# A hybrid decoder block on eight cores: first weight block in two halves, transfers reordered, a cast and table loads moved

## The edit

It sends block 0 as two halves and multiplies by halves, issues it after the third quarter of x, and reorders the other first transfers (`ca` behind x, constants in two parts, rotary tables and x by the landing of weight blocks, `cb` behind the copies of the ring). Stage 3 issues three casts and `first_main` the fourth. `first_main` loads log tables at two places ahead and squares chunk 1 later. The parameter arithmetic of ScalarE and VectorE goes behind the first norm. In `ffn`, VectorE does the fourth rotation of q ahead of two scans.

```
-PREFIX_CASTS = (0, 2, 3, 4)
+PREFIX_CASTS = (0, 2, 3, 3)
...
-            sync.dma_start(out=ca, in_=ca_d).then_inc(sems["l_ca"], 16)
             for i in range(4):
                 part = slice(2 * i * T, (2 * i + 2) * T)
                 sync.dma_start(out=xbuf[0][:, part], in_=x_d[0][:, part]).then_inc(sems[f"l_h{i}"], 16)
+            sync.dma_start(out=ca, in_=ca_d).then_inc(sems["l_ca"], 16)
+            sync.dma_start(out=stage[:, 0:1024], in_=cs_d[:, 0:1024]).then_inc(sems["l_cs"], 16)
+
+            q.wait_ge("l_s0", 16)
             load_rotary(0)
-            sync.dma_start(out=stage, in_=cs_d).then_inc(sems["l_cs"], 16)
-
             q.wait_ge("l_s1", 16)
             load_x(1)
             load_rotary(1)
+            q.wait_ge("l_s2", 16)
+            sync.dma_start(out=stage[:, 1024:1664], in_=cs_d[:, 1024:1664]).then_inc(sems["l_cs2"], 16)
             load_x(2)
-            sync.dma_start(out=cb, in_=cb_d).then_inc(sems["l_cb"], 16)
             load_x(3)
 
             def keep(s):
                 q.wait_ge(f"l_s{s}", 16)
+                if s == 0:
+                    q.wait_ge("l_half", 16)
                 sync.dma_start(out=scr[FIRST[s]], in_=wring[:, s, :]).then_inc(sems[f"l_c{FIRST[s]}"], 16)
 
             for s in range(3):
                 keep(s)
+            sync.dma_start(out=cb, in_=cb_d).then_inc(sems["l_cb"], 16)
...
+            def first_xa():
+
+                for half in range(2):
+                    q.wait_ge("l_s0" if half else "l_half", 16)
+                    w3 = v3(wring[:, 0, :], 8)
+                    for j in range(4):
+                        for c in range(4 * half, 4 * half + 4):
+                            q.wait_ge("d_h", c + 1)
+                            ins = pe.matmul(psum(("xa", 0, j)), lhsT=w3[:, c, j * 128:(j + 1) * 128], rhs=h1(0)[:, c, :],
+                                            start=(c == 0), stop=(c == 7))
+                        if half:
+                            ins.then_inc(sems["pe_xa"], 1)
...
@@ ScalarE, first_main
                 gr_tanh(st, 0)
+                tables(LN)
                 value(st, 2)
...
                 gr_tanh(st, 1)
-                ret_square(st, 1)
+                tables(LN)
                 value(st, 3)
                 qk(st, 2)
+                ret_square(st, 1)
...
@@ ScalarE, start
+            for c in range(8):
+                square("n1", 0, c)
+            norm("n1", 0)
             q.wait_ge("l_ca", 16)
             tables(LN)
             a.activation(out=nsp, in_=lam, func=AF.Exp, scale=-1.0).then_inc(sems["a_sp"], 1)
...
-            for c in range(8):
-                square("n1", 0, c)
-            norm("n1", 0)
...
@@ VectorE, ffn
                     rope("q", nx, 2)
+                    rope("q", nx, 3)
                     scan(nx, 0)
                     scan(nx, 1)
-                    rope("q", nx, 3)
...
@@ VectorE, start
+            for c in range(8):
+                apply_h("n1", 0, c)
             v.tensor_scalar(out=hbr, in0=br, scalar1=0.5, scalar2=None, op0=ALU.mult).then_inc(sems["d_par"], 1)
...
-            for c in range(8):
-                apply_h("n1", 0, c)
...
@@ GpSimd, first_main
                 rope("q", st, 2)
+                cast(1)
                 decayed_k(st, 1)
...
@@ GpSimd, start
-            q.wait_ge("l_h3", 16)
+            q.wait_ge("l_h2", 16)
...
-            for s in range(3):
+            p.dma_start(out=wring[:, 0, 0:2048], in_=wblk[FIRST[0]][:, 0:2048]).then_inc(sems["l_half"], 16)
+            p.dma_start(out=wring[:, 0, 2048:4096], in_=wblk[FIRST[0]][:, 2048:4096]).then_inc(sems["l_s0"], 16)
+            for s in (1, 2):
                 first(s)
```

More of the change, by code:

```diff
@@ L551, in build_nc @@
              + ["p_cst", "p_h", "p_sq", "p_xcb", "p_um", "p_hs", "p_ya", "p_rope", "p_kdc", "p_st", "p_yb", "p_m", "p_hid"]
-             + ["l_xa0", "l_xa1", "l_xb0", "l_xb1", "l_xc0", "l_xc1", "l_h0", "l_h1", "l_h2", "l_h3", "l_ya", "l_yb", "l_ca", "l_cb", "l_cs", "s_oa", "s_ob"]
+             + ["l_xa0", "l_xa1", "l_xb0", "l_xb1", "l_xc0", "l_xc1", "l_h0", "l_h1", "l_h2", "l_h3", "l_ya", "l_yb", "l_half", "l_ca", "l_cb", "l_cs", "l_cs2", "s_oa", "s_ob"]
              + [f"l_w{i}" for i in range(5)] + [f"l_s{i}" for i in range(5)] + [f"l_c{b}" for b in range(30)])
@@ L797, in do @@
                     stat(kind, st, i)
+                elif kind == "xa" and st == 0:
+                    if i == 0:
+                        first_xa()
                 elif kind in ("xa", "ga", "sa", "sb"):
@@ L1760, in prefix @@
                         gated_in(st - 1, j)
+                if st == 0:
+                    q.wait_ge("l_cs2", 16)
+                    p.tensor_copy(out=ident, in_=stage[:, 1024:1152]).then_inc(sems["p_cst"], 1)
+                    p.tensor_copy(out=maskbd, in_=stage[:, 1152:1664]).then_inc(sems["p_cst"], 1)
                 q.wait_ge(*x_in(st + 2, 0))
@@ L1893, in _ @@
             p.tensor_copy(out=wibd, in_=stage[:, 512:1024]).then_inc(sems["p_cst"], 1)
-            p.tensor_copy(out=ident, in_=stage[:, 1024:1152]).then_inc(sems["p_cst"], 1)
-            p.tensor_copy(out=maskbd, in_=stage[:, 1152:1664]).then_inc(sems["p_cst"], 1)
             for st in range(NST):
```

## What the kernel has to compute

```
h  = rmsnorm(x, norm1_g)
xa, ga, q, k, v, gr, sa, sb = split(h @ w_in)
ya = gelu(ga) * rg_lru(conv4(xa))
q, k = rotary(q), rotary(k) * HEAD_DIM ** -0.5
yb = silu(gr) * headnorm(chunkwise_retention(q, k, v))
m  = sigmoid(sa) * (ya @ w_branch_a) + sigmoid(sb) * (yb @ w_branch_b)
x  = x + m @ w_out
x  = x + square(relu(rmsnorm(x, norm2_g) @ w_ff1)) @ w_ff2
return rmsnorm(x, norm_f_g)
```

## The kernel as it stood

| | us |
|---|---|
| time, median of 3 | 1115.71 |
| lowest, highest | 1114.96, 1116.17 |
| profiled execution: time, span | 1112.67, 1111.1 |
| spans of the eight cores | 1105.8 to 1111.1 |

### Profiler output for the unedited kernel

The page is one execution under the profiler, slowest core; times in us unless marked ns, Lnnn a source line. Parts: engine busy times, 40 slices in busy tenths (PEclk is TensorE's granted clock), DMA queues, the critical chain, the costliest instruction groups (busy, mean ns, idle before and its releaser), DMA issues.

```text
span 1111.1 us, 16152 instructions; the slowest of 8 cores (1105.8 to 1111.1 us)
## 1 busy us (share of the span) xinstructions
PE 1021.5 (92%) x5093; PEld 460.9 (41%) x5093; DVE 518.7 (47%) x748; ACT 495.5 (45%) x787; POOL 458.5 (41%) x469
## 2 busy tenths in 40 slices
PE   2888897879999999999998999999989999979995
PEld 0333333334443445444443454444434544424442
DVE  2779896654656314236564142365551423320002
ACT  2688884485445433334455242344553423233101
POOL 2242255436349744024388431152785310326300
PEclk9989999899999999999999999999999999989998
DMA  8999988335969984486566844755668446757631
GB/s 184 254 259 190 152 152 133 124 115 152 184 139 158 153 200 116 152 278 157 133 135 113 204 123 149 268 168 114 139 127 186 117 156 224 119 100 160 152 76 76
DMA packets 23746, 174.75 MB, mean 157 GB/s; under 512 B 2768, under 2 KB 2896, under 8 KB 4432
## 3 DMA queue, kind: packets, MB, share of 16 engines
q0 software_dynamic: 8832, 73.93, 40.2%
q1 hardware_dynamic: 13680, 91.40, 23.6%
q10 hardware_dynamic: 1152, 8.39, 1.8%
HBM read 229.28 MB, written 27.26 MB: 231 GB/s over the span
## 4 chain that ended last, share of the span: by engine, by line
PE 68%; DVE 8%; issue 8%; POOL 6%; ACT 5%; DMA 4%; DVEq 0%; SPq 0%; ACTq 0%; POOLq 0%
PE psF L791 20%; PE psF L778 14%; PE psP L659 11%; PE psP L668 6%; PE psF L769 4%; PE psF L659 3%; PE psX L761 3%; DMA sb_wring<-scr 2%; PE psY L761 2%; DVE sb_R L1341 2%; ACT L836 1%; POOL sb_R L1675 1%; PE psS L649 1%; POOL sb_hid L1753 1%; DVE sb_h L1291 1%
## 5 line engine op out<-in xcount | busy, mean ns | idle before, releaser
L778 PE MATMUL psF<-sb_h,sb_wring 128*128 128x512 bf16 x1024 | 237.2, 384 | 6.9 <-DVE sb_h L1291 3.9
L791 PE MATMUL psF<-sb_hid,sb_wring 128*128 128x512 bf16 x1024 | 231.8, 380 | 0.0
L1753 POOL TENSOR_TENSOR sb_hid<-sb_rl 128x512 bf16<-128x512 f32 x128 | 137.7, 1078 | 144.7 <-ACT sb_rl L1078 144.6
L659 PE MATMUL psP<-sb_h,sb_wring 128*128 128x512 bf16 x624 | 156.2, 391 | 25.9 <-DVE sb_h L1291 10.2
L668 PE MATMUL psP<-sb_wring,sb_h 128*128 128x512 bf16 x592 | 143.7, 387 | 15.1 <-DVE sb_sgr L1368 6.9
L778 PEld LDWEIGHTS psF<-sb_h,sb_wring 128*128 128x128 bf16 x1024 | 100.5, 99 | 134.4 <-issue 18.0
L1078 ACT ACTIVATE sb_rl<-psF 128x512 f32<-128x512 f32 x128 | 76.0, 596 | 159.9 <-PE psF L778 131.5
L791 PEld LDWEIGHTS psF<-sb_hid,sb_wring 128*128 128x128 bf16 x1024 | 97.6, 98 | 110.9
L1455 DVE TENSOR_TENSOR sb_x<-psF,sb_x 128x512 f32<-128x512 f32 x64 | 44.1, 690 | 170.0 <-PE psF L791 146.3
L659 PEld LDWEIGHTS psP<-sb_h,sb_wring 128*128 128x128 bf16 x624 | 61.6, 99 | 109.5 <-issue 44.6
L668 PEld LDWEIGHTS psP<-sb_wring,sb_h 128*128 128x128 bf16 x592 | 57.4, 99 | 87.3 <-issue 23.8
(11 more groups left out here) (189 smaller groups left out, 1314.5 us busy)
## 6 DMA issues: line engine op xcount, KB each, us to landing
sb_wring<-scr SPq DMA_DIRECT2D x67, 1024.0 KB, 6.6
sb_wring<-wblk POOLq DMA_DIRECT2D x53, 1024.0 KB, 10.0
scr<-wblk POOLq DMA_DIRECT2D x13, 1024.0 KB, 18.0
sb_x<-xt SPq DMA_DIRECT2D x10, 1024.0 KB, 14.1
outT<-sb_x ACTq DMA_DIRECT2D x8, 1024.0 KB, 5.4
scr<-sb_wring SPq DMA_DIRECT2D x5, 1024.0 KB, 14.9
sb_x<-xt POOLq DMA_DIRECT2D x2, 1280.0 KB, 8.4
sb_x<-xt SPq DMA_DIRECT2D x4, 512.0 KB, 7.8
```

The lines of the kernel that those rows point to most:

```text
L659: ins = pe.matmul(out, lhsT=w3[:, c, cols], rhs=h1(st)[:, c, :], start=(c == 0), stop=(c == 7))
L778: ins = pe.matmul(out, lhsT=w3[:, c, (u % 4) * 128:(u % 4 + 1) * 128], rhs=H[1][:, c, :], start=(c == 0), stop=(c == 7))
L791: ins = pe.matmul(out, lhsT=w3[:, f, :], rhs=hid[:, f, :], start=(f == 0), stop=(f == 31))
L1753: p.tensor_tensor(out=hid[:, u, :], in0=rl[u % 2], in1=rl[u % 2], op=ALU.mult).then_inc(sems["p_hid"], 1)
```

## Expected

TensorE was taken as the bound, with idle time to win only ahead of 260 us. Start 3, gr block 5.5, tables and rotation 0.5 us sum to 9 us; with a little left for contention, 1107.5 us, range 1101.5 to 1113.

## On the chip

The kernel now needs 1.4% less time.

The changed kernel takes 1100.39 us (median) where the kernel before takes 1115.34 us: ratio 0.9864, 95% interval 0.984 to 0.9888, so about 15 us faster. The forecast was 1107.5 us. The profiled execution of the changed kernel has a span of 1098.8 us; the kernel before had 1111.1 us.

A forecast was written before the change was run, and what follows sets the result against it.

The forecast's parts named there:

- The rotation: In ffn, the fourth rotation of q ahead of the scans: small, 0.5 us together with the log tables loaded ahead.
- Outside the first 260 us TensorE is nearly always busy: Whole kernel: only TensorE's idle time ahead of 260 us can be won, and most edits act there.
- The cast: At gr's load, one fewer cast ahead: lands ten or so us earlier, 6.0 us wait and 1.8 us slow matmuls vanish; 5.5 us net.
- The 2 us that the ScalarE and VectorE chain of the retention: Behind gr's load: this chain gives perhaps 2 us of the gain back, leaving 5.5 us net.
- Contention of the moved cast: In first_main: a little left on the table for the moved cast contending with other loads, within the 1107.5 us.
- a new wait: Behind gr in first_main: moved cast hits loads, 6 us wait returns and grows 3 us; about 1119 us; slower 0.06.
- The log tables: In first_main, tables loaded ahead: small, 0.5 us together with the fourth rotation ahead of the scans.
- The start: First projection: weight transfer issued about 2 us earlier, in halves; convolution starts 3.5 us earlier, the prefix gains 3 us.
- so the whole prefix moves forward by most of that: Prefix stages behind the convolution's start: paced by VectorE, so they keep 3 us of its 3.5 us.

## Looking back

### Why the forecast had the direction and missed the size

The kernel became 15 us faster (1115.3 to 1100.4 us) where 8 us, to 1107.5 us, had been forecast.

The main cause of the measured outcome is two edits of nearly equal weight. Alone in the old kernel, the fourth rotation of q ahead of the scans gave ratio 0.9917 (0.9889 to 0.9945), 1118.9 to 1109.1 us; the moved cast alone gave 0.9927 (0.9901 to 0.9952), 1118.4 to 1110.7 us. Their product is 0.9845, and the whole change has 0.9864 (0.984 to 0.9888): the rest of it adds nothing that the timing shows. In the rotation's case VectorE used to scan twice, and to wait for GpSimd in between, while a projection that TensorE had finished stood in one of the two PSUM banks; now it empties the bank first. In the cast's case the load of gr's weights lands when the casts ahead of it are done, and there is one fewer.

- **The rotation, forecast as a share of 0.5 us.** This is the step that failed. It rested on "Outside the first 260 us TensorE is nearly always busy, so only idle time ahead of that can be won". The page does say nine tenths, but that is up to a tenth of each stage left: before, TensorE lost 6.9 us in six waits for VectorE's rotations, found in its waits from 300 to 980 us, and on four of the eight cores more at half clock behind the longest of them. The stages took 226.1, 224.7 and 226.0 us before and take 222.3, 222.3 and 223.6 us in every kernel that has the edit: 8.6 us as a mean of the cores. The forecast had the waits only up to 330 us in view and carried "busy" over to the rest.
- **The cast, forecast as 5.5 us.** The mechanism was right: one transfer of 1 MB took 26.83 us while casts were under way, TensorE waited 6.0 us for it on the slowest core (5.1 to 10.6 us over the eight) and ran eight matmuls at half clock (3.57 against 1.74 us). The 2 us that the ScalarE and VectorE chain of the retention was to give back were the wrong term. With the cast moved alone the time fell by 7.7 us (5.4 to 11.1 us by the interval, so the time alone does not exclude 5.5 us), and the stretch up to gr's first tanh shrank by 8.7 us, from 45.4 to 36.7 us; with the cast put back into the changed kernel that stretch grew from 35.9 to 43.4 us. Nothing was seen to give time back; that this is because the whole retention chain hangs on that projection fits the order of the code but was not tested by itself.
- **Contention of the moved cast, forecast as a small remainder and, at worst, as a new wait.** In the changed kernel TensorE has no wait for a transfer left between 160 and 300 us, on any core.
- **The log tables, forecast inside the same 0.5 us.** Taking them back lengthened the stretch behind gr from 55.6 to 57.7 us: 2.1 us. The row of one table load shows 1.28 us, and two were moved. The Trainium skill, "ScalarE: Activation LUTs", section "What ACT_TABLE_LOAD costs", gives about 1283 ns for a load and about 1380 ns more for a drain; the trace agrees on the load (1.28 us) and shows the next activation 0.01 us behind it (209.83 + 1.28 = 211.11, next start 211.12 us) and the load itself 0.02 us behind the cast ahead of it, so the drain doesn't show here.
- **The start, forecast as 3 us through the prefix.** The convolution did start 3.2 us earlier. What failed is the step that the prefix is paced by VectorE, "so the whole prefix moves forward by most of that": it is also paced by transfers on SyncE's queue. In the changed kernel the rotary table of stage 3 was 58 us on its way, VectorE waited 13.2 us for it and TensorE 8.24 us for VectorE, and stage 4 began 7 us later than in the old kernel's profile (159.3 against 152.1 us, means of eight cores). With the old start put back, the other edits kept, the time was 1099.8 us, ratio 0.9838 (0.9799 to 0.9878): the same as with the new start within the intervals, and not the 3 us slower that the forecast implies (0.989). The old start has the same trouble on three or four cores of eight in three of four profiles, and the slowest core counts. The range of 1101.5 to 1113 us missed by 1.1 us at its low end.

By these numbers the rotation (8.6 us), the cast (7.7 us) and the tables (2.1 us) make 18.4 us; the kernel before with just these three edits took 19 us less beside it (1118.9 to 1099.8 us), and the whole change made 15 us beside other executions of the kernel before. That leaves room for a new start that costs up to 3 us where 3 us of gain were forecast, but the intervals don't resolve it. The terms were off in both directions: rotation, cast and tables together by 12 us too little, the start by about 3 us too much. So it is in part by luck that the forecast missed by 7.1 us only.

What holds the rotary table up is only narrowed down. It stands behind copies of the ring on one queue, while GpSimd's casts run beside it, one behind the other (in the old kernel they landed 6.6 to 11.1 us apart), and it landed at 151.40 us, 0.2 us behind the last of three casts. Gr's load in the old kernel landed 0.3 to 1.0 us behind the last of four casts, on each of the eight cores. The Trainium skill, "DMA: Bandwidth & Descriptors", section "Queues, rings and completion order", says that each engine alternates between its queue rows packet by packet; by that rule the loads from SyncE should get a share beside the casts. No run shows what share they get: a 1 MB load took 26.83 us beside casts and landed when they were over, and the quickest load of that size from the scratch in the first 260 us took 4.7 us. Moving one 768 KB load off its new place freed one core of eight wholly and two in part.

### What to carry to other kernels

A page that says nine tenths busy leaves a tenth in every slice: ask the trace for the bottleneck engine's waits over the whole span, sum them by cause, and look at what each edit does to those causes, before calling an edit small. When an engine empties PSUM banks for TensorE and also has work that waits for a third engine, put the emptying first. When a load on the critical path shares the DMA engines with bulk transfers, price the wait and the slow matmuls behind it in full unless another chain is seen to end at the same time; and when the start of a transfer queue is reordered, look at when its last transfers land, on every core.

### What the runs showed of the hardware

- The time of a transfer depends more on what runs beside it than on its size: gr's load of 1 MB took 26.83 us beside casts, and the quickest load of that size from the scratch, in the first 260 us, took 4.7 us; stage 3's rotary table, 256 KB, took 13.1 us before and 58.3 us in the changed kernel.
- A load issued by SyncE while several casting transfers of GpSimd were queued landed just behind the last of them: gr's load by 0.3 to 1.0 us on all eight cores of the kernel before (194.19 against 193.84 us on core 4).
- Cores with the same code part into two groups in the same execution: with the old start, the norm of stage 4 begins at 150 to 155 us on some cores and at 159 to 162 us on others. On the first, stage 3's rotary table had landed at 138.9 us or earlier, on the others at 148.6 us or later.
- A stop of 2.23 us of TensorE was followed by 3.4 us at the lower of its two clock levels (granted clock 0.5), behind 99 us at the upper level, on core 4; without the stop the granted clock of that core stayed at 1.0 for 706.6 us from 268.0 us on. The same stop was followed by the lower level on four of the eight cores only, and the stops of 1.65 us in the next two stages by it on none.
